# Low parts of weights ahead of the modulation's pieces in a fused feed-forward stage

## The chip, the cores and the metric

One core of one Trainium2 chip. The metric is the device time of one execution, in microseconds. The kernel before takes 3547.6 us, the median of three runs (3545.83 to 3552.74).

## The reference

The reference runs two blocks of a transformer-like network on 512 tokens of width 1024, in float32. The first block has latent attention, gated linear attention and two MLPs. The second has a gated delta network, a retention layer, and after each of them a gated feed-forward part with a short convolution. It is the first of these two feed-forward parts that is touched. Cut to what matters:

```
g, u = split(h @ w_up)                                # 1024 -> 2 x 2816
y = (silu(causal_dwconv(g, conv_w) + conv_b) * u) @ w_down   # three taps
x = layer_norm(ALPHA * x + (1 + gate) * y)
mod = e @ ada_w[l] + ada_b[l]    # for each layer l, 1024 -> 6144: two shifts, scales and gates; e from the input c alone
```

The last line is the modulation. That of the next layer (the retention layer's) does not depend on x, so the kernel computes it on the side, while the feed-forward stage runs.

## The kernel before, in words

All activations lie in SBUF, channels over partitions, in blocks of 128; the 22 blocks of the hidden width are HIDB. Weights come from HBM in groups, in two ring buffers (`wring`), loaded by SyncE (line 619). The load of a group is issued when TensorE has begun the group before it, that is, when the buffer is free.

Products of float32 are made from three products of a faster format. ScalarE makes the high part of a weight group (`high_weights`, line 1853), VectorE the rest, its low part (`split_weights`, line 2549: `w_lo` = `wring` - `w_hi`). Both work in halves; TensorE (line 824) waits for the first half of the low part at the start of a group, and for the second half in its middle. A group of the up projection has 1 MB, 48 products of 128x512.

The up stage is a loop of eleven passes (`ffn`, line 3186 for VectorE, 1607 for TensorE, 2266 for ScalarE). A pass has two groups: group 0 gives two blocks of the gate side, group 1 two blocks of the other side. What each engine does in a pass, in its program order:

- TensorE: group 0; first block of group 1; the sum of the modulation's products of this pass (`mod_sum`, line 971, eight products of one column, 0.79 us), for which it waits until the eighth piece is done; second block of group 1.
- ScalarE: high parts of group 1; copy of group 0's result (line 2273), once TensorE has it; SiLU after the convolution (line 2275); high parts of the next pass's group 0; high part of the hidden block (line 2281).
- VectorE: four pieces of the modulation; low parts of group 1; the other four pieces; convolution (lines 3203 and 3205), for which it waits for ScalarE's copy; low parts of the next pass's group 0 (in the last pass, of the down stage's group 0); product of the two sides (line 3218), for which it waits for TensorE's group 1; low part of the hidden block (line 3220).
- GpSimd: the transfers of the modulation's pieces (line 808), 256 KB each, in one queue of its own.

A piece (`mod_piece`, line 2476) multiplies 128x512 of `ada_w` by one value per partition and adds it to a sum (lines 2488 for the first, 2490 for the others). There are eight in a chunk and one chunk in a pass. They have four buffers (`rows_or_mod` twice, `rstd`, and a part of `tab`): piece p + 4 can be loaded only when piece p has been used. The names of a piece's transfer in the trace are those of the buffer.

The twelfth chunk lies in the down stage (`down_residual`, line 3175), which has sixteen groups of 704 KB, four to each of four rounds: VectorE makes the low parts of group 1, then all eight pieces, then goes on to the residual (`add_residual`), which makes the low parts of group 2b + 2 ahead of block b (the table `before`) and those of group 2b + 3 behind it. TensorE asks for the sum of this chunk in the middle of the third round.

The second feed-forward stage (`ffn(1)`, `down_residual(1, ...)`) runs the same code with no pieces in it.

Of the kernel before, what the change touches and what calls it, by code (L numbers as in the profile page):

```python
# [14 lines left out]
DB = D // P  # L15
# [79 lines left out]
MOD_CHUNKS = 6 * D // MOD_N  # L95
# [54 lines left out]
def first_and_second_block(nc, A, out):  # L150
    ctx = ExitStack()
    with ctx:
# [288 lines left out]
        def unit(stage, j):  # L441

            return acc[:, (UNIT0[stage] + j) % 2]
# [17 lines left out]
        def half_group(stage, it, j, h):  # L461

            return 2 * (SPLIT0[stage] + j) + h + 1 + it * (2 * GROUPS[stage])

        def half_cols(stage, j):

            return HALF_COLS.get((stage, j), HALF_COLS[stage])
# [39 lines left out]
        def finished(eng, stage, it, j):  # L507

            eng.wait_ge(acc_ready, UNIT0[stage] + j + 1 + it * UNITS[stage])

        def emptied(eng, stage, it, j, back=0):

            u = UNIT0[stage] + j
            eng.wait_ge(acc_free[u % 2], u // 2 + 1 - back * (UNITS[stage] // 2) + it * (UNITS[stage] // 2))
# [7 lines left out]
        def free(ins, stage, j):  # L522

            ins.then_inc(acc_free[(UNIT0[stage] + j) % 2], 1)
# [30 lines left out]
        def dyncol(name, i):  # L555
            t, r, _ = VEC[name]
            return cols[:, t, bass.ds(i + r, 1)]
# [13 lines left out]
        def piece(phase, it, p, by=1):  # L571

            s = p % MOD_SLOTS[phase]
            done = FIRST_USES + sum(MOD_CHUNKS * DB // n for n in MOD_SLOTS[:phase] if s < n)
            return by * (done + p // MOD_SLOTS[phase] + 1) + it * (by * MOD_PIECES[phase] // MOD_SLOTS[phase])
# [1797 lines left out]
        def _(dve):  # L2373
# [102 lines left out]
            def mod_piece(phase, it, p, vs):  # L2476

                i, k = divmod(p, DB)
                s = p % MOD_SLOTS[phase]
                if k == 0:  # L2480
                    dve.wait_ge(mod_summed, MOD_CHUNKS * phase + max(i - (i > 0), 0) + 1 + it * (MOD_PIECES[phase] // DB))
                else:
                    dve.wait_ge(mod_used[(p - 1) % MOD_SLOTS[phase]], piece(phase, it, p - 1) + 1)
                dve.wait_ge(mod_loaded[s], piece(phase, it, p, 16))
                for j, v in enumerate(vs):
                    a = mod_acc[:, i % 2, j, :]
                    if k == 0:
                        ins = ts(a, mod_w[s], cs[:, k, v:v + 1], None, MUL)
                    else:
                        ins = stt(a, mod_w[s], cs[:, k, v:v + 1], a, MUL, ADD)  # L2490
                ins.then_inc(mod_used[s], 1)
# [50 lines left out]
            def split_weights(stage, it, j, parts=(0, 1), src=None):  # L2542

                s = (GROUP0[stage] + j) % 2
                n = half_cols(stage, j)
                for h in parts:
                    c = slice(h * n, (h + 1) * n)
                    dve.wait_ge(w_high, half_group(stage, it, j, h))
                    tt(w_lo[s][:, c], (wring[s] if src is None else src)[:, c], w_hi[s][:, c].bitcast(F32), SUB).then_inc(w_split, 1)  # L2549
# [625 lines left out]
            def down_residual(i, l, x0):  # L3175

                stage = f"ffn{i}_down"
                split_weights(stage, 0, 1)
                if i == 0:
                    for p in range(DB):  # L3180
                        mod_piece(2, MOD_CHUNKS - 1, p, (2,))
                before = {b: [(stage, *divmod(2 * b + 2, 4))] for b in range(7)}
                after = {b: [(stage, *divmod(2 * b + 3, 4))] for b in range(7)}
                add_residual(stage, l, 3, x0, f"ln{i}f", 2 * i + 1, before, after, 2 if i == 0 else None)

            def ffn(i):
                up = f"ffn{i}_up"

                def pair(it, last):
                    def pieces(p0):  # L3190
                        for p in range(p0, p0 + 4 if i == 0 else p0):
                            mod_piece(2, it, p, (2,))

                    pieces(0)
                    split_weights(up, it, 1)
                    pieces(4)
                    emptied(dve, up, it, 0)
                    for tap in (2, 0, 1):
                        for b in range(2):
                            w = dyncol(f"conv_w{i}", it * 2 + (HIDB * tap + b))  # L3200
                            s = gpad[:, b, tap:tap + SEQ]
                            if tap == 2:
                                ins = ts(gconv[:, b, :], s, w, dyncol("conv_b", it * 2 + (HIDB * i + b)), MUL, ADD)
                            else:
                                ins = stt(gconv[:, b, :], s, w, gconv[:, b, :], MUL, ADD)
                            if tap != 1:
                                st.did(ins)
                        if tap != 1:
                            st.settle()
                    ins.then_inc(f_conv, 1)  # L3210
                    if not last:
                        split_weights(up, it + 1, 0)
                    else:
                        split_weights(f"ffn{i}_down", 0, 0)
                    dve.wait_ge(f_silu, it * 1 + (HIDB // 2 * i + 1))
                    finished(dve, up, it, 1)
                    h = hid2[:, bass.ds(it * 2, 2), :]
                    free(tt(h, gsilu, unit(up, 1), MUL), up, 1)
                    dve.wait_ge(h2_high, it * 1 + (HIDB // 2 * i + 1))
                    tt(wide_lo[:, bass.ds(it * 2, 2), :], h, hid2_hi[:, bass.ds(it * 2, 2), :].bitcast(F32), SUB).then_inc(h2_split, 1)  # L3220

                with dve.Fori(0, HIDB // 2 - 1) as it:
                    st.enter(it, 2 * 2)
                    pair(it, False)
                st.leave(HIDB // 2 - 1)
                pair(HIDB // 2 - 1, True)

            dve.wait_ge(o_split, OUT0["gdn_out"] + 6)
# [4 lines left out]
            dve.memset(gpad[:, :, 0:2], 0.0).then_inc(f_conv, 1)  # L3233
            ffn(0)
            down_residual(0, 2, 40)
            layer_norm("ln0f", 1, DB * 5, False, ("ret_head", 0, 0))

# [83 lines left out]
            dve.memset(gpad[:, :, 0:2], 0.0).then_inc(f_conv, 1)  # L3321
            ffn(1)
            down_residual(1, 3, 56)
            layer_norm("ln1f", 3)

# [72 lines left out]
```

## Time and profile before

| | |
|---|---|
| median of three runs | 3547.6 us |
| the profiled execution | 3540.57 us |
| its span | 3538.9 us |
| TensorE (PE) busy | 3384.7 us, 96% |
| TensorE weight loads (PEld) | 2896.5 us, 82% |
| VectorE (DVE) busy | 1960.8 us, 55% |
| ScalarE (ACT) busy | 1282.3 us, 36% |
| GpSimd (POOL) busy | 229.5 us, 6% |
| DMA | 334.98 MB, mean 95 GB/s |

The times are those of one execution. The span runs from the first to the last instruction. An engine is busy while it executes an instruction; a matmul's busy time includes its overlap with the next. Issuing a transfer is short on the queue that issues it; when it lands stands apart, in microseconds from the issue. The page gives the granted clock of TensorE as a share of 2.4 GHz: 1.00 is full speed and 0.50 is 1.2 GHz.

### The profile page before, as it was taken

The numbers are of one execution on the slowest core, as the hardware profiler recorded it, in microseconds if no ns is written. First come the engines' busy times: TensorE is split into PE (matmuls) and PEld (weight loads), VectorE is DVE, ScalarE is ACT, GpSimd is POOL, SyncE is SP. The second block draws the span as 40 slices with busy tenths as digits, with TensorE's granted clock in tenths as the row PEclk, the third lists the DMA queues.
The fourth block names the chain that finished last, engine by engine and source line by source line (L and its number), as shares of the span: only waits on it lengthen the run. The fifth ranks groups of instructions, "written<-read, shape, count | busy, mean of one in ns | idle before, by whom it ended". The sixth has DMA issues, their size and how long they took to land.

```text
span 3538.9 us, 46300 instructions
## 1 busy us (share of the span) xinstructions
PE 3384.7 (96%) x17662; PEld 2896.5 (82%) x17662; DVE 1960.8 (55%) x2780; ACT 1282.3 (36%) x1660; POOL 229.5 (6%) x388
## 2 busy tenths in 40 slices
PE   8999989999999999999989999899998999999998
PEld 5899979999987887787768888678877888778886
DVE  5756564544456554645466677577635333454444
ACT  4455451312324333433353444332323222433332
POOL 1101010101000000111100000122100000000000
PEclk9999999999999999999999999999999999999999
DMA  6322123323321111554421111155533222222232
GB/s 221 107 66 70 62 72 104 113 92 116 103 74 36 48 53 55 164 166 152 157 83 37 36 36 48 45 193 174 169 103 99 76 74 71 68 75 95 95 90 89
DMA packets 298161, 334.98 MB, mean 95 GB/s; under 512 B 17617, under 2 KB 266321, under 8 KB 297937
## 3 DMA queue, kind: packets, MB, share of 16 engines
q1 hardware_dynamic: 265008, 232.93, 21.0%
q0 software_dynamic: 29440, 96.49, 8.8%
q10 hardware_dynamic: 3617, 4.26, 0.4%
q8 instruction: 62, 1.02, 0.1%
q14 instruction: 34, 0.28, 0.0%
HBM read 331.55 MB, written 2.10 MB: 94 GB/s over the span
## 4 chain that ended last, share of the span: by engine, by line
PE 86%; DVE 7%; issue 2%; DMA 2%; ACT 2%; DVEq 0%; ACTq 0%; SPq 0%; POOLq 0%; POOL 0%
PE acc L824 66%; PE sc L824 6%; PE sc L1517 2%; DMA wring<-in_mlp_w 1%; PE sc L971 1%; PE acc L1517 1%; PE acc L1715 1%; DVE d_col L2650 1%; PE acc L1107 1%; DVE w_lo L2549 1%; DMA wring<-in_ada_w 1%; DVE xT L3149 0%; ACT arena L1939 0%; PE acc L1374 0%; PE acc L1489 0%
## 5 line engine op out<-in xcount | busy, mean ns | idle before, releaser
L824 PE MATMUL acc<-x_lo,w_hi 128*128 128x512 f32 (+1 forms) x2288 | 860.9, 376 | 1.7 <-DVE xT L3114 1.1
L1853 ACT ACTIVATE w_hi<-wring 128x1024 fp32r<-128x1024 f32 (+3 forms) x452 | 421.8, 979 | 1026.4 <-DMA wring<-in_mlp_w 485.3
L2549 DVE TENSOR_TENSOR w_lo<-wring,w_hi 128x1024 fp32r<-128x1024 f32 (+3 forms) x450 | 491.1, 1130 | 536.4 <-ACT w_hi L1853 535.6
L824 PEld LDWEIGHTS acc<-x_lo,w_hi 128*128 128x128 f32 x2288 | 433.8, 190 | 68.9 <-issue 4.1
L824 PE MATMUL acc<-hid_hi,w_hi 128*128 128x512 f32 (+1 forms) x1120 | 412.6, 368 | 7.8 <-DVE arena L2731 4.1
L824 PE MATMUL acc<-hid_hi,w_lo 128*128 128x512 f32 (+1 forms) x1120 | 408.5, 365 | 0.0
L824 PE MATMUL acc<-x_hi_holes,w_hi 128*128 128x512 f32 x768 | 306.3, 399 | 15.7 <-DVE x_lo L2701 13.9
L824 PE MATMUL acc<-x_hi_holes,w_lo 128*128 128x512 f32 x768 | 304.6, 397 | 0.0
L824 PE MATMUL acc<-hid_lo,w_hi 128*128 128x384 f32 (+1 forms) x768 | 271.3, 353 | 0.0
L824 PE MATMUL acc<-x_hi,w_hi 128*128 128x384 f32 (+2 forms) x704 | 243.3, 346 | 14.7 <-DVE x_lo L2704 6.2
L824 PE MATMUL acc<-x_hi_seq,w_hi 128*128 128x512 f32 x576 | 230.0, 399 | 17.8 <-DVE x_lo L2704 12.6
L824 PE MATMUL acc<-x_hi,w_lo 128*128 128x384 f32 (+2 forms) x704 | 240.9, 342 | 0.0
L824 PEld LDWEIGHTS acc<-hid_hi,w_hi 128*128 128x128 f32 x1120 | 210.4, 188 | 35.9 <-DVE arena L2731 7.3
L824 PEld LDWEIGHTS acc<-hid_hi,w_lo 128*128 128x128 f32 x1120 | 210.4, 188 | 24.0
L824 PE MATMUL acc<-x_hi_seq,w_lo 128*128 128x512 f32 x576 | 225.8, 392 | 0.0
L824 PEld LDWEIGHTS acc<-x_hi_holes,w_hi 128*128 128x128 f32 x768 | 146.0, 190 | 50.7 <-issue 16.2
L824 PE MATMUL acc<-wide_lo,w_hi 128*128 128x512 f32 x480 | 187.1, 390 | 0.0
L824 PEld LDWEIGHTS acc<-x_hi_holes,w_lo 128*128 128x128 f32 x768 | 145.6, 190 | 33.3
L2490 DVE SCALAR_TENSOR_TENSOR tab<-rows_or_mod,cs,tab 128x512 f32<-128x512 f32 x204 | 147.9, 748 | 30.1 <-DMA rows_or_mod<-in_ada_w 26.7
L808 POOL DMA_DIRECT2D rows_or_mod<-in_ada_w x176 | 94.6, 538 | 890.6 <-DVE tab L2490 389.6
L824 PEld LDWEIGHTS acc<-hid_lo,w_hi 128*128 128x128 f32 x768 | 144.3, 188 | 9.5
L824 PEld LDWEIGHTS acc<-x_hi,w_hi 128*128 128x128 f32 (+1 forms) x704 | 134.0, 190 | 21.6 <-issue 15.2
(465 smaller groups left out, 6129.8 us busy)
## 6 DMA issues: line engine op xcount, KB each, us to landing
wring<-in_mlp_w SPq DMA_DIRECT2D x64, 1024.0 KB, 5.5
rows_or_mod<-in_ada_w POOLq DMA_DIRECT2D x208, 256.0 KB, 3.2
wring<-in_ffn_up SPq DMA_DIRECT2D x44, 1024.0 KB, 5.1
wring<-in_ret_w_in SPq DMA_DIRECT2D x24, 1024.0 KB, 5.1
rstd<-in_ada_w POOLq DMA_DIRECT2D x88, 256.0 KB, 3.3
wring<-in_ffn_down SPq DMA_DIRECT2D x32, 704.0 KB, 4.7
wring<-in_gdn_w_in SPq DMA_DIRECT2D x16, 1024.0 KB, 5.6
tab<-in_ada_w POOLq DMA_DIRECT2D x40, 256.0 KB, 3.4
```

Of the source, the lines that this page charges most:

```text
L808: pool.dma_start(mod_w[s], w[:, k, bass.ds(it * (per * MOD_N) + i * MOD_N, MOD_N)]).then_inc(mod_loaded[s], 16)
L824: ins = pe.matmul(o, lhsT, rhs, start=start, stop=stop)
L971: last = pe.matmul(mod_psum[:, bass.ds(it * (MOD_PIECES[phase] // DB * per * nv) + c, 1)], mod_acc[:, i % 2, v, m * P:(m + 1) * P], ones[: ...
L1107: last = pe.matmul(unit(S, 9 + 2 * n)[:, 0, 0:P], vtok[:, k, e * P:(e + 1) * P], probT[:, n % 2, k * P:(k + 1) * P], start=k == 0, stop=k ...
L1517: last = pe.matmul(o[:, e, t], left[:, e, t], right[:, e, t], start=True, stop=True)
L1715: last = pe.matmul(unit(S, 8 + j)[:, i, t * P:SEQ], r_v[:, t, m // CTX, m % CTX:m % CTX + P], r_s[:, t, 0:SEQ - t * P], start=t == 0, stop ...
L1853: f(w_hi[s][:, c], (wring[s] if src is None else src)[:, c], ACT.Copy).then_inc(w_high, 1)
L2490: ins = stt(a, mod_w[s], cs[:, k, v:v + 1], a, MUL, ADD)
L2549: tt(w_lo[s][:, c], (wring[s] if src is None else src)[:, c], w_hi[s][:, c].bitcast(F32), SUB).then_inc(w_split, 1)
L2650: st.did(dve.tensor_reduce(small[:, s, 0:1], i, XY, MAX))
```

## The change

In every pass of the up loop the low parts of group 1 come first, and all eight pieces behind them. In the down stage, the low parts of group 2 are made between piece 4 and piece 5 of the twelfth chunk, and no longer ahead of block 0 of the residual; there the table `before` starts at block 1 for the first feed-forward stage. For the second stage, both edits give the same program as before. Instructions are neither added nor taken out.

```
                 stage = f"ffn{i}_down"
                 split_weights(stage, 0, 1)
-                if i == 0:
-                    for p in range(DB):
-                        mod_piece(2, MOD_CHUNKS - 1, p, (2,))
-                before = {b: [(stage, *divmod(2 * b + 2, 4))] for b in range(7)}
+                for p in range(DB if i == 0 else 0):
+                    if p == DB // 2:
+                        split_weights(stage, 0, 2)
+                    mod_piece(2, MOD_CHUNKS - 1, p, (2,))
+                before = {b: [(stage, *divmod(2 * b + 2, 4))] for b in range(1 - i, 7)}
                 after = {b: [(stage, *divmod(2 * b + 3, 4))] for b in range(7)}
...
+                    split_weights(up, it, 1)
                     pieces(0)
-                    split_weights(up, it, 1)
                     pieces(4)
```

## Rows read from the trace of the kernel before

**Rows 1.** The page, part 1: busy time, share of the span and instructions by engine.
```profile
PE 3384.7 (96%) x17662; PEld 2896.5 (82%) x17662; DVE 1960.8 (55%) x2780; ACT 1282.3 (36%) x1660; POOL 229.5 (6%) x388
```

**Rows 2.** Windows, ten passes: us, then busy by engine, clock, DMA share, GB/s.
```profile
2323.70:2554.40 230.70, 230.70 (x1040) 189.14 (x1039) 163.85 (x201) 71.02 (x70) 44.18 (x80) 1.00 0.57 180
```

**Rows 3.** Waits of TensorE, 2300 to 2690: us in total, times, longest.
```profile
PE acc L824 <- DVE w_lo L2549: 4.2, 2, 2.4
```

**Rows 4.** Chain that ended last, one pass: start, us, what.
```profile
2340.03 0.78 PE sc L971 x8
...
2363.11 0.79 PE sc L971 x8
```

**Rows 5.** Timeline of VectorE, one pass: start, us, instruction, in brackets idle before.
```profile
2350.31 0.48 DVE L2488 TENSOR_SCALAR tab<-rows_or_mod,cs 128x512 f32<-128x512 f32 x1
...
2353.16 2.35 DVE L2549 TENSOR_TENSOR w_lo<-wring,w_hi 128x1024 fp32r<-128x1024 f32 x2
...
2358.91 1.00 DVE L3203 TENSOR_SCALAR arena<-sq,cols 128x512 f32<-128x512 f32 x2 [0.28 <-ACT sq L2273]
```

**Rows 6.** Timelines of ScalarE and of SyncE in the same pass.
```profile
2351.98 2.01 ACT L1853 ACTIVATE w_hi<-wring 128x1024 fp32r<-128x1024 f32 x2 [2.93 <-DMA wring<-in_ffn_up]
...
2357.97 0.37 SPq L619 DMA_DIRECT2D wring<-in_ffn_up  x1
```

**Rows 7.** Timeline of GpSimd in the same pass: first and fourth transfer for pieces 5 to 8.
```profile
2351.43 0.54 POOL L808 DMA_DIRECT2D rows_or_mod<-in_ada_w  x1 [14.48 <-DVE tab L2488]
...
2353.88 0.54 POOL L808 DMA_DIRECT2D tab<-in_ada_w  x1 [0.34 <-issue]
```

**Rows 8.** DMA issues, 2351 to 2354.5: count, KB each, us to landing.
```profile
tab<-in_ada_w POOLq DMA_DIRECT2D x1, 256.0 KB, 3.5
```

**Rows 9.** DMA issues, 2356 to 2360.5, and the last from 2449 to 2452.3.
```profile
wring<-in_ffn_up SPq DMA_DIRECT2D x1, 1024.0 KB, 8.7
...
rstd<-in_ada_w POOLq DMA_DIRECT2D x1, 256.0 KB, 7.5
tab<-in_ada_w POOLq DMA_DIRECT2D x1, 256.0 KB, 7.6
...
tab<-in_ada_w POOLq DMA_DIRECT2D x1, 256.0 KB, 6.4
```

**Rows 10.** DMA queues, 2361 to 2364: packets, MB, share of 16 engines.
```profile
q1 hardware_dynamic: 780, 0.80, 78.3%
q0 software_dynamic: 64, 0.21, 18.7%
```

**Rows 11.** First pass: timelines of ScalarE, TensorE and VectorE; a DMA issue at 2315.
```profile
2305.59 2.01 ACT L1853 ACTIVATE w_hi<-wring 128x1024 fp32r<-128x1024 f32 x2
...
2311.13 0.50 PE L824 MATMUL acc<-x_hi_holes,w_hi 128*128 128x512 f32 x1 [1.78 <-DVE w_lo L2549]
...
2315.24 1.06 DVE L3203 TENSOR_SCALAR arena<-sq,cols 128x512 f32<-128x512 f32 x2
...
2321.51 2.36 DVE L2549 TENSOR_TENSOR w_lo<-wring,w_hi 128x1024 fp32r<-128x1024 f32 x2 [2.07 <-ACT w_hi L1853]
...
rstd<-in_ada_w POOLq DMA_DIRECT2D x1, 256.0 KB, 5.7
```

**Rows 12.** Down stage: timelines of ScalarE and of VectorE.
```profile
2566.93 1.48 ACT L1853 ACTIVATE w_hi<-wring 128x704 fp32r<-128x704 f32 x2 [0.19 <-DMA wring<-in_ffn_down]
...
2567.69 1.54 DVE L2490 SCALAR_TENSOR_TENSOR tab<-rows_or_mod,cs,tab 128x512 f32<-128x512 f32 x2 [2.79 <-DMA rows_or_mod<-in_ada_w]
...
2570.72 1.69 DVE L2549 TENSOR_TENSOR w_lo<-wring,w_hi 128x704 fp32r<-128x704 f32 x2
```

**Rows 13.** Windows, columns as in rows 2: two stretches after idle, one of idle.
```profile
1418.00:1422.50 4.50, 0.03 (x1) 0.01 (x1) 2.71 (x5) 3.58 (x6) 0.00 (x0) 1.00 0.00 0
1422.50:1426.00 3.50, 3.48 (x10) 2.74 (x11) 3.27 (x6) 3.44 (x6) 0.00 (x0) 0.60 0.40 106
...
2571.75:2575.00 3.25, 3.25 (x14) 2.71 (x15) 1.32 (x2) 0.00 (x0) 0.00 (x0) 1.00 0.34 96
```

## The prediction

> **What bounds the kernel now.** I read the page first: TensorE is busy for 96% of the span [rows 1]. So a microsecond counts only if TensorE stands still in it. The stretch that the diff touches is the first feed-forward stage: eleven passes of the up projection, then the down projection. Over ten of its passes TensorE is busy for all of the 230.70 us, at the full clock of 2.4 GHz [rows 2]. Its list of waits over the whole stage has one entry that the edit can reach: two waits for low parts, 4.2 us together, the longer 2.4 us [rows 3]. The chain of waits runs on TensorE alone there, and gives the length of a pass: the sum of the modulation's products (line 971) stands at 2340.03 and again at 2363.11, so 23.08 us [rows 4]. The change can therefore win about 4.2 us, and whatever it delays past TensorE's need is lost once in every pass.
>
> Below I count from the start of a pass, that is when TensorE begins the first product of group 0. For the pass in the rows this is 2346.8: less the 0.79 us of line 971 a pass has 22.3 us for 96 products, 0.232 each, so group 1 follows after 48 of them, 11.1 us later (SyncE issues the load that this start releases at 2357.97 [rows 6]), the sum of line 971 is due at +16.3 (2363.11), and the next pass begins at +23.08.
>
> **Part 1: the passes of the up loop.** In the kernel before, VectorE goes into the first four pieces at 2350.31 (+3.5), as soon as it has made the last pass's product. It takes the low parts of group 1 at 2353.16 (+6.35), the other four pieces after them, and is at the convolution at 2358.91 (+12.1) [rows 5]. ScalarE makes the high parts of group 1 from 2351.98 [rows 6], when their load has landed, so the first low part can't begin before about +6.3. That is where it begins already. So moving the low parts ahead of the first four pieces makes them no earlier. VectorE stands idle for 2.7 us instead, and takes all eight pieces from +8.6 on (6.35 and a pair of 2.35 less 0.1 of overlap). The four pieces that lay in that idle time come after it.
>
> VectorE's own cost would be only this delay. But the pieces have four buffers: piece 5 needs the transfer that GpSimd issues once piece 1 has freed its buffer. In the rows GpSimd issues 1.12 us after piece 1 begins, and the fourth of the issues comes 2.45 us after the first (2351.43 and 2353.88) [rows 7]. Now they fall at +9.75 to +12.2 in place of +4.6 to +7.1. Two covers are gone with that. The low parts no longer lie between piece 4 and piece 5. And the transfers no longer run alone: at +11.2 SyncE issues the next megabyte of weights. Alone, the fourth lands in 3.5 us [rows 8]. The transfers that lie beside that weight load in the kernel before are the ones for the next pass, issued at +10.0 to +12.5, and of these the third and fourth need 7.5 and 7.6 us in one pass, the fourth 6.4 in the pass where it is shortest; the weight load 8.7 [rows 9]. In the middle of it the weights' queue moves 780 packets and GpSimd's 64 [rows 10]. In the kernel before nobody waits for them: they have a whole half pass. The new ones would be issued some 0.3 us earlier against the weight load, so I take 7.1 for the fourth, with 6.4 and 7.6 as the ends that contention gives and 3.5 (uncontended) as the far lower bound.
>
> A rule of the Trainium skill bears on this: DMA: Bandwidth & Descriptors, "Queues, rings and completion order", says that an engine serves its queues in turn, a packet each. The trace's 780 against 64 doesn't look like that. By the rule the two queues would share evenly and the pieces land sooner; this is the first rival below.
>
> So piece 8 lands at 12.2 + 7.1 = +19.3 and is done 0.8 later, at +20.1. The sum was due at +16.3: TensorE waits 3.8 us. VectorE starts the convolution at +20.1 too. From there a chain that the first pass shows without a wait for a transfer runs to the next pass: convolution at 2315.24, SiLU and high part on ScalarE, low part begun at 2321.51 [rows 11] and its first half 1.2 us long, together 7.45 us. The next pass can begin at +27.55. TensorE itself, from the sum to the end of group 1, needs 6.8 us, so would be there at +26.9; the chain over VectorE and ScalarE ends last. That is +4.5 us a pass. All else keeps its distance: the load of group 1 is released by the pass's start, lands 5.1 us later, and the next four transfers follow pieces 5 to 8 by about 1 us, the last at about +21, landed before the next pass begins.
>
> The clock is the open cost. After the 4.5 us of idle TensorE at 1418 the granted clock is 0.60 over the next 3.5 us, that is some 2.8 us at 1.2 GHz; after the 2.4 us before 2571.75 [rows 3] it stays at 1.00 [rows 13]. The new wait of 3.8 us is nearer to the first. If the clock falls, TensorE loses about 1.7 us, ends group 1 at 28.6 and the pass costs 1.05 more. The row lies near, but not each wait has to do it, so I take half, 0.5. Bounds: 0 (no fall), and 2.5 (a fall of twice that length, 3.4 us lost: 20.1 + 6.8 + 3.4 = 30.3, less 27.55, rounded down). Ends of a pass: +3.8 (6.4 us, no fall) to +7 or so. Taken: +5.0.
>
> **The first and the last pass.** In the first pass TensorE finishes group 0 at 2309.35 and begins group 1 at 2311.13, when the low part has come; this is the wait of 1.78 us [rows 11]. The high parts are ready from 2306.64 (2305.59 and 1.05), so with the change the low parts come at 2307.9 and this wait goes: -1.8. Then the pieces: from 2309.05, fourth issue 3.55 us later at 2312.6, which is 3.1 us behind the weight load. A transfer at about that distance or more needs 5.7 us in the first pass of the kernel before [rows 11]. Landed 2318.3, done 2319.1, next pass at 2326.6 in place of 2323.7; with the 0.5 for the clock +3.4, the gain of 1.8 already in it. Nine passes at +5.0 make +45. The last has a smaller load behind it (704 KB) and smaller halves: +3.2.
>
> **Part 2: the down stage.** Here the pieces wait: piece 5 starts at 2567.69 and the low parts of group 2 at 2570.72 [rows 12], so TensorE stands until 2571.75, the 2.4 us of [rows 3]. The high parts are there from 2566.93 [rows 12], first half at 2567.7. With the low parts before piece 5 they start at about 2567.75, the first is done at 2568.6, before TensorE's need at 2569.35: -2.4. The four pieces after it end at about 2572.4, as the low parts did, so the residual of block 0 (2572.32 before) is late by a tenth; the sum of this chunk is asked for two rounds later. The second feed-forward stage has no pieces and comes out the same.
>
> **Sum.** +3.4 + 45 + 3.2 - 2.4 = +49 us. On the profiled execution's 3540.57 (span 3538.9) this is 3590; that execution lies 7.0 under the median of the three runs, and the forecast stands on the median: 3547.6 + 49 = 3596.5.
>
> **Rivals.**
> *Even sharing of the transfers.* If the two queues split the rate, the fourth lands after about 4.7 us (3.5 and 1.2 for the part that is shared), piece 8 is done at +17.7, the next pass begins at +25.1: +2.0 in each pass, no fall of the clock. About +20 - 4.2 = +16: 3563. For it: the first of the contended transfers is quick. Against: [rows 9, 10]. 10%.
> *The clock falls long in every pass.* +2.5 in place of 0.5 in eleven passes: +22, 3618. For it: the clock row of the longer wait [rows 13]; against: TensorE is otherwise fully busy in each pass. 12%.
> *Nothing comes of it.* If the transfers for pieces 5 to 8 get out ahead of the weights they need 3.5: piece 8 done at +16.5, next pass at about +23.9, ten times 0.8 less 4.2: +4, 3551, near to no change. 5%.
> *Faster.* Only if piece 8 is done by +15.6 (23.08 less 7.45), so that the chain is never last; the two waits are then gone for nothing: 3543.4. It needs a fourth transfer of 2.6 us; the row has 3.5 where nothing runs beside it. 3%.
> The forecast has 70%. That the edit misses its target is no rival: both waits' low parts move ahead in program order.
>
> **How the numbers follow.** A time can be told from no change here beyond 0.2%, 7 us. Faster is the last rival, 3%; same is the third and half of what lies about it, 5%; all else is slower, 92%. The range goes from contention's lower end without a fall (3.8 a pass, +35: 3582), widened towards even sharing, to the rival with the long falls: 3574 to 3618.
>
> **What would show it.** Passes of some 28 us; line 971 waiting 3 to 5 us for the last piece in each pass; VectorE's waits for in_ada_w of several us a pass, and 2.7 us idle ahead of the low parts of group 1; transfers of the pieces with a median near 7 us in place of 3 for the third and fourth; the waits of 1.8 and 2.4 us gone; the second stage as before. Wrong if the piece transfers land in 4 us beside a weight load, or if passes stay near 23 us.

## The result and the profile after

The changed kernel takes 3615.63 us (median of 5 runs, 3607.86 to 3616.84), the kernel before 3547.6 us. The ratio is 1.0189, 95% interval 1.0175 to 1.0202: 68 us slower. The forecast was 3596.5 us, in a range of 3574 to 3618; the direction was right, the size more than a quarter too small. What came lies near the upper end of the range, at what the rival of the long falls priced at 3618.

The profiled execution takes 3615.63 us, span 3613.9. First TensorE's waits between 2310 and 2630, where the eleven passes lie now (us in total, times, longest), against [rows 3]:

```profile
PE sc L971 <- DVE tab L2490: 43.5, 11, 4.3
```

The two old waits for low parts are gone from the stage. In their place is one wait in each pass, at the sum of the modulation's products, for VectorE's eighth piece: 43.5 us in all. The window over the same stretch, against [rows 2] (us, then busy by engine, clock, DMA share, GB/s), and one that begins with a sum:

```profile
2310.00:2630.00 320.00, 276.48 (x1102) 222.83 (x1101) 178.22 (x217) 75.76 (x76) 47.21 (x88) 0.89 0.44 142
...
2383.11:2393.00 9.89, 9.88 (x34) 8.24 (x35) 6.12 (x9) 2.96 (x3) 0.54 (x1) 0.68 0.19 55
```

TensorE was busy throughout, at a clock of 1.00. Now it is busy for 276 of 320 us, and its mean clock is 0.89. The second row shows where: around the end of each wait (from 1.6 us before it to 1.0 us after it) the clock falls to 1.2 GHz, for 6.8 us in nine passes and 3.4 us in the other two. Nearly all of that lies between the sum and the end of group 1, and there it makes TensorE the last engine to finish the pass; at full clock it would not be, as the run with filling products below shows. The chain of waits over a pass and the ends of the loop (start, us, what), against [rows 4]:

```profile
2322.73 1.86 PE sc L971 x8
...
2362.55 5.05 DMA wring<-in_ffn_up
2367.63 1.07 ACT w_hi L1853
...
2374.57 7.63 DMA tab<-in_ada_w
2382.22 0.76 DVE tab L2490
2383.11 1.86 PE sc L971 x8
2384.98 7.97 PE acc L824 x25
2393.10 4.93 DMA wring<-in_ffn_up
...
2623.90 1.05 PE sc L971 x8
```

TensorE alone made up this chain before. Now a pass goes: weight load, high part, low parts, a piece's transfer of 7.6 us, the last piece, the sum, and TensorE at half its clock. From the first sum to the last are 301.2 us in place of ten times 23.08: 30.1 a pass, +7.0. VectorE in such a pass, against [rows 5]:

```profile
2368.72 2.36 DVE L2549 TENSOR_TENSOR w_lo<-wring,w_hi 128x1024 fp32r<-128x1024 f32 x2 [2.65 <-ACT w_hi L1853]
2371.00 0.48 DVE L2488 TENSOR_SCALAR tab<-rows_or_mod,cs 128x512 f32<-128x512 f32 x1
...
2375.21 0.75 DVE L2490 SCALAR_TENSOR_TENSOR tab<-rows_or_mod,cs,tab 128x512 f32<-128x512 f32 x1 [1.28 <-DMA rows_or_mod<-in_ada_w]
2376.49 0.75 DVE L2490 SCALAR_TENSOR_TENSOR tab<-rows_or_mod,cs,tab 128x512 f32<-128x512 f32 x1 [0.53 <-DMA rows_or_mod<-in_ada_w]
2380.51 0.75 DVE L2490 SCALAR_TENSOR_TENSOR tab<-rstd,cs,tab 128x512 f32<-128x512 f32 x1 [3.27 <-DMA rstd<-in_ada_w]
```

The low parts begin 6.2 us after SyncE's load at the start of the pass (2362.55), against 6.3 before (2353.16, with the load at 2346.87), so practically no earlier; ahead of them VectorE is idle for 2.65 us. Then the first four pieces run, and each of the next waits for its transfer (the last row is piece 7; piece 8 follows at 2382.22, after 0.96 us). The issues of 2372 to 2375 (count, KB each, us to landing), against [rows 8, 9]:

```profile
rows_or_mod<-in_ada_w POOLq DMA_DIRECT2D x2, 256.0 KB, 3.3
rstd<-in_ada_w POOLq DMA_DIRECT2D x1, 256.0 KB, 6.7
tab<-in_ada_w POOLq DMA_DIRECT2D x1, 256.0 KB, 7.6
```

SyncE issues the load of the next group 0 at 2373.65, so the third transfer goes out at the same time (2373.69) and the fourth 0.9 us behind it (2374.57). And the queues from 2376 to 2379 (packets, MB, share of 16 engines), against [rows 10]:

```profile
q1 hardware_dynamic: 589, 0.60, 63.3%
q0 software_dynamic: 69, 0.23, 22.9%
```

### The profile page after: what moved, and what is told of

Read it like the earlier page. It is cut to its first block, busy times and chain, and to the rows that moved or that the text cites. A ratio compares the mean times of both kernels' runs of the same rounds, so it can differ in the third digit from the quotient of the medians.

```text
span 3613.9 us, 46300 instructions
## 1 busy us (share of the span) xinstructions
PE 3423.8 (95%) x17662; PEld 2921.9 (81%) x17662; DVE 1962.6 (54%) x2780; ACT 1281.6 (35%) x1660; POOL 228.3 (6%) x388
## 4 chain that ended last, share of the span: by engine, by line
PE 80%; DVE 8%; DMA 5%; issue 4%; ACT 3%; POOL 0%; DVEq 0%; SPq 0%; ACTq 0%; POOLq 0%
PE acc L824 60%; PE sc L824 6%; DMA tab<-in_ada_w 2%; PE sc L1517 2%; DMA wring<-in_ffn_up 1%; PE sc L971 1%; PE acc L1517 1%; PE acc L1715 1%; DMA wring<-in_mlp_w 1%; DVE arena L2501 1%; DVE d_col L2650 1%; PE acc L1107 1%; ACT w_hi L1853 1%; DMA wring<-in_ada_w 1%; DVE w_lo L2549 1%
## 5 line engine op out<-in xcount | busy, mean ns | idle before, releaser
L824 PE MATMUL acc<-x_hi_holes,w_hi 128*128 128x512 f32 x768 | 316.4, 412 | 14.0 <-DVE x_lo L2701 13.9
L824 PE MATMUL acc<-x_hi_holes,w_lo 128*128 128x512 f32 x768 | 312.1, 406 | 0.0
```

The source lines that it names most:

```text
L824: ins = pe.matmul(o, lhsT, rhs, start=start, stop=stop)
```

## The experiments

Medians of 4 to 12 runs each. The runs of the kernel before beside them have medians of 3548.7 to 3549.0, so the ratios count, not the last microsecond.

**One part alone.** The up loop without the down part, and the down part without the up loop:

```
-                    pieces(0)
                     split_weights(up, it, 1)
+                    pieces(0)
                     pieces(4)
```

> Only the up loop's part of the change: low parts of group 1 ahead of all eight pieces; the down stage as in the kernel before. Theory A (the whole loss is in the passes, the down part wins its 2.4 us): 68 us and 2.4 us more than the kernel before, about 3618 us, with the wait of 2.4 us for low parts back in the down stage. Rival (the down part costs too, since its pieces 5 to 8 end later): below 3615 us.

> Only the down part: low parts of group 2 between piece 4 and piece 5; the passes as in the kernel before. Theory A: TensorE's wait of 2.4 us goes, 3545 us, passes of 23.08 us. Rival: the wait is handed on to the next group or to the residual, no change, 3547.6 us.

The first: 3618.66 us, ratio 1.0196 (1.0181 to 1.0211), as theory A has it. The second: 3543.70, ratio 0.9986 (0.9975 to 0.9997), and run again:

> The down part alone once more, for a narrower interval: 2.4 us less than the kernel before, ratio 0.9993, if the wait of 2.4 us is all that it wins; 1.0000 if nothing.

3543.10, ratio 0.9983 (0.9970 to 0.9997). TensorE's waits in the stage, down part alone:

```profile
PE acc L824 <- DVE w_lo L2549: 1.9, 1, 1.9
```

The 2.4 us are gone and not handed on: from the sum of the last pass to that of the twelfth chunk are 83.7 and 83.4 us in the two traces of this version, and 86.0 before. The 1.9 us of the first pass is still there. Both intervals lie below 1 and hold the 0.9993 that 2.4 us are; whether it wins more they don't say. This is the one version that beats both kernels. So all of the loss lies in the loop.

**The clock apart from the wait.** TensorE works through its wait:

```
                             if i == 0 and b == 1:
+                                for _ in range(18):
+                                    pe.matmul(sc[:, 0, 0, :], w[0][:, 0, 0:P], x_lo[:, 0, CTX:T],
+                                              start=True, stop=True)
                                 mod_sum(2, it, 0, 1)
```

> The changed kernel, with 18 more products of 128x512 on TensorE ahead of the sum of each pass, into a bank that nobody reads, so that TensorE works through most of its wait of 4.3 us (18 x 0.232 = 4.2 us). Theory A (a third of the loss is the fall of the clock: 6.8 us at 1.2 GHz make TensorE the last to finish a pass): clock full, the sum still at about +20.7, next pass set by VectorE's and ScalarE's chain at +28.1, 3597 us in all (3593 to 3603). Rival C (the fall is a companion, VectorE's chain would have taken as long): 3612 to 3618 us. If the products only lengthen TensorE's path, over 3618 us.

3600.08 us, ratio 1.0139 (1.0121 to 1.0156): theory A. The window over its passes:

```profile
2310.00:2620.00 310.00, 301.29 (x1335) 242.16 (x1335) 180.91 (x220) 78.82 (x80) 47.23 (x88) 1.00 0.46 149
```

And its chain of waits from the fourth transfer to the next pass (start, us, what):

```profile
2400.57 7.01 DMA tab<-in_ada_w
2408.11 0.16 issue
2408.27 1.01 DVE arena L3207 x2
...
2413.41 1.05 ACT w_hi L1856
2414.48 1.24 DVE w_lo L2552
2415.72 0.28 issue
2416.00 0.49 PE acc L824
```

More work on TensorE made the kernel faster by 0.5%, some 18 us, since the clock stays at 1.00. Sums follow each other by 28.45 us on average (284.5 for ten) in place of 30.1, and the pass is set by VectorE and ScalarE, as the forecast had it: TensorE waits 0.7 to 0.8 us for the low parts at the start of the next.

**The transfers made small.** Each brings 64 columns, and VectorE reads them eight times:

```
+                        n = 64 if phase == 2 else MOD_N
-                        pool.dma_start(mod_w[s], w[:, k, bass.ds(..., MOD_N)])
+                        pool.dma_start(mod_w[s][:, 0:n], w[:, k, bass.ds(..., n)])
...
+                        m = m[:, 0:64].unsqueeze(1).to_broadcast([P, 8, 64])
```

> The changed kernel, but each piece's transfer for this modulation brings 64 of its 512 columns (32 KB in place of 256 KB), and VectorE reads these 64 eight times over, so its work keeps its length; the other 448 columns of each product are left out. Theory A (the loss is the transfers' time beside the weight load): they land in about 2.2 us, piece 8 is done at about +15.2 us, the sum due at +16.3 does not wait, the chain to the next pass ends at +22.7, before TensorE at +23.08: passes of 23.1 us, clock full, about 3543.4 us (both old waits gone). Rival B (the later place of the pieces in VectorE's order costs by itself, whatever the transfers do): passes stay well over 24 us, more than 3560 us.

3580.15 us, ratio 1.0083 (1.0067 to 1.0100). That is not the 3543.4 of theory A as I had put it: nearly half of the loss stays, with passes of 26.3 us on average, and B stays possible. The issues from 2346.5 to 2348:

```profile
wring<-in_ffn_up SPq DMA_DIRECT2D x1, 1024.0 KB, 5.7
rows_or_mod<-in_ada_w POOLq DMA_DIRECT2D x1, 32.0 KB, 2.1
rstd<-in_ada_w POOLq DMA_DIRECT2D x1, 32.0 KB, 3.7
tab<-in_ada_w POOLq DMA_DIRECT2D x1, 32.0 KB, 5.0
```

With an eighth of the bytes, the transfer that is issued behind the weight load still takes 5.0 us, where the one issued before the load takes 2.1. So their size is not the matter; their place beside the weight load is. I had priced them at 2.2 each and missed that. B would say that they are slow by the way they are issued. The next run tells these apart.

**The weight load held back.**

```
                     for j in range(2):
+                        if i == 0 and j == 0:
+                            sp.wait_ge(mod_loaded[3], piece(2, it, 3, 16) - 16)
                         load(f"ffn{i}_up", it, j, ...)
```

> The changed kernel, but SyncE issues the 1 MB load for a pass's group 0 only when the transfers of all eight pieces of the pass before it have landed. The run with small transfers showed that even 32 KB transfers take up to 5 us beside the weight load. Theory A2 (it is the weight load ahead of them that makes the transfers late, whatever their size): the fourth lands in 3.1 to 3.5 us, piece 8 is done at about +16.3, the sum waits hardly or not, the next pass begins at about +23.7 (16.3 and the chain of 7.45): 3550 us (3545 to 3556). The weight load lands at about +21, before ScalarE asks for it. Rival (the transfers are late by the way GpSimd issues them, in their new place behind the low parts): passes over 26 us, more than 3575 us.

3588.75 us, ratio 1.0113 (1.0094 to 1.0131). The mechanism came, the time did not. Issues from 2346 to 2353 (count, KB each, us to landing):

```profile
wring<-in_ffn_up SPq DMA_DIRECT2D x1, 1024.0 KB, 7.6
...
tab<-in_ada_w POOLq DMA_DIRECT2D x1, 256.0 KB, 3.4
```

TensorE's waits over the passes (us in total, times, longest):

```profile
PE acc L826 <- DVE w_lo L2551: 20.7, 8, 3.2
PE sc L973 <- DVE tab L2492: 5.7, 3, 3.3
```

With nothing beside it the fourth transfer takes 3.4 us, from the same place in VectorE's order, and the waits at the sum fall from 43.5 to 5.7 us. That settles where the wait at the sum comes from, against B. The time doesn't: it lies above the 3575 us that the rival named. But the trace shows what holds the passes at 27.3 us on average: the weight load, issued some 5 us later, now meets the next pass's pieces, takes 7.6 us, and comes last. The wait moved to the low parts of group 0; I had put the load's landing at +21 with nothing beside it, and it came at +24.

**The sum behind group 1.**

```
                         for b in range(2):
-                            if i == 0 and b == 1:
-                                mod_sum(2, it, 0, 1)
...
                         last.then_inc(acc_ready, 1)
+                        if i == 0:
+                            mod_sum(2, it, 0, 1)
```

> The changed kernel, but TensorE takes the sum of a pass's pieces behind group 1, not between its two blocks. TensorE then does not wait for piece 8; its idle time lies at the end of the pass, where it waits for the next low parts, about 5 us, so the clock should still fall. Theory A (the fall costs only because it slows TensorE between the sum and the end of group 1, where nothing else is later; at the start of a pass VectorE is later than TensorE by more than the fall takes): passes of 28 to 28.6 us, 3597 to 3603 us, as with the filling products, though the granted clock is low in as many stretches as in the changed kernel. Rival C2 (a fall costs its 3.4 us wherever it comes): 3612 us and more.

3583.91 us, ratio 1.0099 (1.0080 to 1.0118): below both, so neither account foresaw it. The clock fell six times in the loop, not eleven, and the passes are not all of 28 us. TensorE's timeline at the starts of three passes:

```profile
2357.78 0.47 PE L824 MATMUL acc<-x_hi_holes,w_hi 128*128 128x512 f32 x1 [1.02 <-DVE w_lo L2549]
...
2385.77 0.77 PE L824 MATMUL acc<-x_hi_holes,w_hi 128*128 128x512 f32 x1 [4.78 <-DVE w_lo L2549]
...
2411.19 0.48 PE L824 MATMUL acc<-x_hi_holes,w_hi 128*128 128x512 f32 x1
```

A long pass of 28.0 us, then a short one of 25.4. The timeline of SyncE in the long pass and in the short one, the load for the next pass's group 0:

```profile
2369.52 0.37 SPq L619 DMA_DIRECT2D wring<-in_ffn_up  x1
...
2399.75 0.37 SPq L619 DMA_DIRECT2D wring<-in_ffn_up  x1
```

The timeline of GpSimd in the short pass, its fourth transfer:

```profile
2398.59 0.54 POOL L808 DMA_DIRECT2D tab<-in_ada_w  x1 [0.34 <-issue]
```

And the DMA issue of the fourth transfer, in the long pass and in the short one (us to landing at the end):

```profile
tab<-in_ada_w POOLq DMA_DIRECT2D x1, 256.0 KB, 6.9
...
tab<-in_ada_w POOLq DMA_DIRECT2D x1, 256.0 KB, 3.4
```

In the long pass the load goes out 1.0 us ahead of the fourth transfer (2370.49), which takes 6.9 us. TensorE then idles for 4.8 us, its clock falls, and group 0 of the next pass runs slowly. So that pass's load goes out late, 1.2 us behind the fourth transfer, which takes 3.4 us; TensorE needs 24.8 us for the 96 products in place of 22.3 and is last, so the pass ends without idle time or a fall, and the next one is long again. One run shows both prices of the same transfer, and what differs is the order of the two issues. What a fall costs alone this run can't tell: here it also changes that order. C2's 3612 us did not come; but theory A's premise, that VectorE is later than TensorE by more than the fall takes, doesn't hold in the short passes.

**How far the low parts can move.** Two or three pieces ahead of them, in every pass, or the new order in the first pass alone; all with the down part.

```
-                    split_weights(up, it, 1)
-                    pieces(0)
-                    pieces(4)
+                    pieces(0, n)          # n = 2 or 3
+                    split_weights(up, it, 1)
+                    pieces(n, 8)
```

> The down part as changed; in the passes two pieces, then the low parts of group 1, then six pieces. Theory A2: buffers 1 and 2 are free at +4.6 and +5.4 and their transfers are landed by +8.5; pieces 3 and 4 free theirs at +8.6 and later, issued at +9.8 and +10.5, ahead of the weight load (+11.2), so they land in 3.1 and 3.8 us; piece 8 is done at about +15.1, the chain ends at +22.6, just under the 23.08 of TensorE. Passes of 23.1 us, both old waits gone: 3543 to 3546 us. If any transfer slips behind the weight load, passes of 24 to 26 us and 3555 us or more.

> As the run with two pieces first, but three pieces, then the low parts, then five. Theory A2: only the last transfer is issued behind the low parts, at +9.8, lands at +12.9, piece 8 is done by +14; passes of 23.08 us. In the first pass the low part comes 0.75 us later than with two pieces first, so 0.9 of the 1.8 us is won, and 2.4 in the down stage: 3544.3 us (3541 to 3547).

The first-pass version takes pass 0 out of VectorE's loop:

```
+                    pair(0, False, True)
+                with dve.Fori(1 if i == 0 else 0, HIDB // 2 - 1) as it:
```

> The down part as changed, and the low parts ahead of the eight pieces in the first pass alone, which is taken out of VectorE's loop. Theory A2: the first pass loses its wait of 1.8 us and gets the new one (piece 8 done at about 2319.1 in place of 2315.2, the sum due at 2315.0, the chain to the second pass 3 us late), so the first pass is 3 us and more longer than before and the clock may fall once; the other passes stay at 23.08: 3548 to 3553 us. If the first pass's transfers land ahead of the weight load, 3543.4 us.

Two first: 3559.20, ratio 1.0032 (1.0019 to 1.0045), its other branch: passes of 24.1 us, VectorE waits 1.4 and 1.5 us for the third and fourth transfer of a pass, and the fourth, though it goes out 0.3 to 0.5 us ahead of the load, takes 4.0 to 5.0 us. Three first: 3547.77, ratio 1.0003 (0.9993 to 1.0013), 3 us above what I expected, no change. Here the fourth transfer goes out 1.1 to 1.3 us ahead of the load and takes 2.9 to 3.2 us in the ten passes behind the first, although it is still issued behind the low parts; these passes take 23.3 us. What I missed in both is the first pass: there the load is ahead, and TensorE waits 4.4 and 2.9 us at the sum. First pass alone: 3550.22, ratio 1.0004 (0.9992 to 1.0016), in its range: the new wait in this one pass is 4.2 us and eats both gains.

## Why the prediction was right in its direction and short in its size

*The low parts can't come earlier.* Right: 6.2 us after the pass's first load, 2.65 us of VectorE idle, and in eleven passes only the first had a wait to win.

*The pieces' transfers lose their cover and land beside the weight load.* Right, and shown from both sides: the fourth takes some 3.4 us without the load beside it and 6.8 to 7.6 with it (4.6 in the first pass, where the load is 3.2 us ahead), from the same place. I took 7.1, and 5.7 for the first pass. My lower end of 6.4 was misread: in the kernel before, the pass at 2498 has 5.9 us. Nothing hung on it.

*The next pass at +27.55.* A little short. With the clock kept up, the pass is 28.45 on average. In the rows of the filled kernel the chain from the convolution to the next pass is 7.7 us (2408.27 to 2416.00), not 7.45, and the convolution, behind the eighth piece, begins 0.3 us later than my +20.1 in this pass and 0.7 on average. That makes 0.9 us a pass, 9 to 10 us in all.

*The clock.* This term was set too low. The prediction said: "The row lies near, but not each wait has to do it, so I take half, 0.5." The clock fell in all eleven passes, mostly for 6.8 us. Against the filled kernel the falls cost 1.7 us a pass, 0.5% or some 18 us in all, where I had 5.5. These 12 to 13 us and the 9 to 10 of the step before make 22: the stage is 71 us longer in the profiled execution (75.0 in the whole span less 4.2 ahead of the stage), where I had 49. The medians differ by 68, 19 over the forecast.

The row that I leaned on, a fall of 3.4 us after 4.5 us of idle, was one sample of a length that comes in several sizes. The trace of the kernel before has another, nearer to the forecast wait, that the forecast doesn't use (timeline of TensorE, and the window behind it, columns as above):

```profile
1408.12 1.22 PE L858 MATMUL sc<-sq,base_tab 128*128 128x512 f32 x1 [4.09 <-ACT sq L1760]
...
1408.12:1412.98 4.86, 4.86 (x6) 2.04 (x7) 4.86 (x9) 1.89 (x3) 0.00 (x0) 0.50 0.00 0
```

After 4.09 us of idle the clock is at 1.2 GHz for all of the 4.9 us that follow. It would have made the long fall more than a rival of 12%.

That this rival's 3618 us lies so near is in part luck. It had a chain of 27.55 us and 2.5 for the fall; measured are 28.45 and 1.7. Its two errors cancel, to 30.05 against 30.1.

The Trainium skill, TensorE: Matmul & The Clock Gate, "HAM oscillation — how this bites in real kernels", tells of a kernel whose TensorE waits for a transfer in every tile and starts each tile at the low clock. The trace agrees, eleven falls in eleven passes. I had not weighed it in the forecast. The shorter waits of the kernel with small transfers were not followed by a fall each time, but seven times in eleven.

*The down part.* Right: the wait of 2.4 us is gone in the trace, and both medians of this part alone lie below the kernel before; in the whole change it drowns.

*The rivals.* Even sharing of the queues did not come: the fourth transfer took 7.6 us where this rival had 4.7, 0.60 MB went over the weights' queue against 0.23 over GpSimd's in the same 3 us, and even 32 KB take 5.0 us. The Trainium skill's rule in DMA: Bandwidth & Descriptors, "Queues, rings and completion order", is that an engine takes a packet from each queue in turn; these counts neither confirm nor refute it. The profile's packets are of unlike size (589 in 0.60 MB, 69 in 0.23 MB), and no run shows that one of them is one of the rule's; that turns mean equal shares was my own step. The third rival needed the transfers ahead of the load, and the fourth went out 0.9 us behind it. The last rival, a gain, would have needed a transfer of 2.6 us; the shortest that any of the kernels shows at full size is 2.8.

The profiled spans differ by 75.0 us, the medians by 68, since the execution profiled before lies 7.0 under its median. Of the 75, 4.2 lie ahead of the stage (ScalarE's function load at its start is at 2308.52, before at 2304.30), where nothing was changed.

Open: why a small transfer issued behind the load waits for most of it. The runs show that it does, not by what mechanism.

## What to carry to other kernels

Work that fills an engine's idle time also paces the transfers behind its buffers. Before moving it, follow each buffer it frees to the issue of the next transfer, and ask what large load goes out beside that. Where a loop gets a new wait on TensorE in every pass, price the fall of the clock for every pass, at the longest that the trace shows after a wait of that size, in the stretch that follows, and see whether it makes TensorE the last one there.

## What the runs showed of the hardware that I had not expected

A transfer of 32 KB, issued 0.9 us behind a 1 MB load on another queue, took 5.0 us, against 2.1 for one issued 0.8 us ahead of it. Bytes did not set its time.

Waits of 1.0 to 1.9 us were followed by the low clock in passes of some 26 us with one such wait each. In the kernel with small transfers this sum (timeline of TensorE) waited 1.63 us:

```profile
2353.61 1.05 PE L972 MATMUL sc<-base_tab,tab 128*128 128x1 f32 x8 [1.63 <-DVE tab L2495]
```

The window behind it has a clock of 0.80 (columns as above):

```profile
2353.61:2362.00 8.39, 8.39 (x34) 6.87 (x35) 5.96 (x8) 2.96 (x3) 0.53 (x1) 0.80 0.02 4
```

There the clock fell after seven of eleven waits: the first, of 3.8 us, and six of 1.0 to 1.9 us. The single 2.4 us of [rows 13] left it up.
